# One core, two layers with PEER experts: the first layer's prompt tiles gather u and v rows together and weigh them two pairs at a time

## The chip, the cores and the metric

One core of one Trainium2 chip. The metric is the device time of one launch in microseconds. Three runs of the kernel before gave 2403.67, 2404.98 and 2408.53, median 2404.98.

## The reference

Two layers over two streams: 128 sample tokens (8 x 16) and 256 prompt tokens, D = 1024. In each layer

```
x += gate1 * W_out [ poolmix(zA) | chunk-gMLP(zU, zV) | diff-attn(zQ, zK, zVV) ],  z = W_in h
q = hf @ w_pq;  scores against 2 x 128 sub keys for each of 8 heads;  top 16 of each, top 16 of their 256 sums
a = einsum('tkd,td->tk', u_tab[ei], hx)          # 128 experts of each token
w = gt * gelu(a)
x += gate2 * einsum('tk,tkd->td', w, v_tab[ei])
```

The u and v tables hold 16384 rows of 1024 float32 (4 KB) each for a layer. For each of the 6 x 128 tokens (two layers of three tiles) 128 rows of u and 128 of v are fetched, which is most of all bytes moved.

## The kernel before, in words

**Units and tiles.** Work comes in four units: n = 0 the sample stream in layer 0, 1 the prompt stream in layer 0, 2 and 3 the same in layer 1. A tile is 128 tokens, so there are tiles 0 (unit 0), 1 and 2 (unit 1), 3 (unit 2), 4 and 5 (unit 3). A unit has a front: norm, 18 chunks of in-projection, pool, gMLP and attention, 8 chunks of out-projection (512 KB of weights each), a second norm, 16 chunks of query projection with key scores and top-k (576 KB each), and for each tile a last top-k that gives the experts' indices and gates. Then follow its tiles' experts.

**The experts.** In HBM a row of u and its row of v lie side by side, 8 KB. An indirect gather on POOL brings one row for each of 128 tokens, one token in a partition. For most tiles (TURNED) the u rows of all 128 experts come first, 4 KB each: DVE multiplies each with the tokens' h and sums (`dot`, L869 to L878), h standing in PSUM banks 0 and 1 (`tokens`, L1301). After 128 of them ACT takes the gelu of the whole tile (`gelu`, L562), DVE multiplies by the gates (`weights`, L881), PE turns them (`turn_weights`, L1324), and ACT spreads them into Wd (`diagonals`, L583). Then the v rows come and PE weighs four at a time in four column quarters of 128x32 (`batch`, L1348 to L1361). For this order of tokens the indices are turned too (`turn_indices`, L1313). FUSED tiles (4 and 5) fetch u and v with one gather of 8 KB (a pair, L492): DVE makes the dot, ACT gelu, gate and a diagonal matrix (`weigh_diagonal`, L569 to L581), PE multiplies the v half by it, 128x128, two halves of 512 columns, each in two records (`weigh_one`, L1332 to L1346).

**What sets the order.** ORDER (L112 to L124) lists all gathers by hand; each has a position. In layer 0 it is u0, v0 mixed at its end with u1, u1 and u2 mixed with v1, v1, v2; in layer 1 u3, v3 and the pairs of tiles 4 and 5. POOL issues in this order (L476 to L502) into a ring of NR = 18 slots of 4 KB (a pair takes two), after the holder of the slot has been released: a u row by its dot, a v row by its batch, a pair by its weighing. Every engine walks the same list with its own `gathers(to)` (ACT L536, DVE L851, PE L1278) and makes its row work up to a position. `tick(n, k)` calls it ahead of step k of front n, at `tick_at(n, k)` (L158): the steps are spread by weights (COST) over SPAN[n], a stretch of positions. So on each engine, in its own order, row work up to a position, a front's step, row work up to the next position. In a projection step u the DVE makes the dots, then top-k of step u - 1 (L1091 to L1098); PE its row work, the product of step u (L1574) and the scores of u - 1 (L1563); ACT the copies of both. Front 2 runs at positions 385 to 751, beside u1, u2 and v1; front 3 at 772 to 1128, beside u3, v3.

**Row work and outputs.** At the end of a tile ACT copies the sum to SBUF (`outputs`, L591), PE turns it (`turn_outputs`, L1364), DVE adds it to x (`y_residual`, L886).

Of the kernel before, what the change touches and what calls it, by code (L numbers as in the profile page):

```python
# [42 lines left out]
C_ID, C_ONE, C_BLK, C_MP, C_MS, C_IOTA, C_SEL, C_CNT = 0, 128, 256, 384, 512, 640, 768, 804  # L43
# [43 lines left out]
NR = 18  # L87
# [48 lines left out]
SIZE = [2 if kind == "f" else 1 for kind, n in ORDER]  # L136
# [52 lines left out]
def build(nc, a, o):  # L189

    ctx = ExitStack()
    with ctx:
# [28 lines left out]
        eF = own("eF", [P])  # L221
        cT = own("cT", [KD, 32])
# [71 lines left out]
        ysb = [hg[g][:].rearrange("p k n -> p (k n)")[:, 0:D] for g in range(2)]  # L294
# [1411 lines left out]
```

## Time and profile before

| | us |
|---|---|
| median of 3 runs (2403.67 to 2408.53) | 2404.98 |
| the profiled execution's own time | 2407.72 |
| its span | 2405.9 |
| busy: PE, DVE, ACT, POOL | 1548.9, 1380.2, 441.2, 1253.7 |
| mean granted TensorE clock | 0.839 |

The profile is of one execution of its own; the lines of the page and of the trace are in microseconds from the start of its span. In a timeline the bracket at the end of a row is the idle time of that engine just before, and what ended it. A row `x4` stands for four records of one line that follow each other; its length is from the first start to the last end. L numbers are lines of the kernel.

### The profile page before, as it was taken

Reading aid. Unit: us, or ns where it says so; the run is one execution under the profiler, and the core shown is the slowest. Engines: PE = TensorE matmul, PEld = TensorE weight load, DVE = VectorE, ACT = ScalarE, POOL = GpSimd, SP = SyncE. Lnnn points to the kernel's source line nnn. Section 1 sums busy time; section 2 is a strip of 40 time slices with the busy share of each in tenths; the row PEclk is TensorE's granted clock in tenths of the full one; section 3 lists DMA queues with packets and bytes.
Section 4 is the critical chain, followed back from the end, with each engine's and each line's share of the span. In section 5 each row is a group of like instructions: output and inputs, shape, how many; then the busy total and the mean of one; then the engine's idle time right before and its main releaser. Section 6 shows DMA issues by size and latency. Waiting matters only on the chain.

```text
span 2405.9 us, 22712 instructions
## 1 busy us (share of the span) xinstructions
PE 1548.9 (64%) x7578; PEld 840.8 (35%) x7578; DVE 1380.2 (57%) x3240; ACT 441.2 (18%) x1328; POOL 1253.7 (52%) x1345
## 2 busy tenths in 40 slices
PE   4978857785300264545665594589577777777777
PEld 2646745551000242213331183456122223322222
DVE  1227999635599945545315288934545557544444
ACT  1122311210000010100100021121033333333333
POOL 2111656656776665675667764755743334333332
PEclk8988878898655587667888796799899998999999
DMA  9998999999999999999999999999999999999997
GB/s 377 390 418 288 399 409 402 409 409 409 409 409 402 369 393 409 409 409 410 409 409 409 409 409 408 390 410 409 408 420 420 420 420 406 420 420 420 420 420 327
DMA packets 223435, 969.19 MB, mean 403 GB/s; under 512 B 25716, under 2 KB 26740, under 8 KB 184280
## 3 DMA queue, kind: packets, MB, share of 16 engines
q0 software_dynamic: 191104, 850.51, 87.8%
q1 hardware_dynamic: 32208, 117.22, 12.6%
q8 instruction: 62, 1.02, 0.2%
q14 instruction: 53, 0.43, 0.0%
q10 hardware_dynamic: 8, 0.01, 0.0%
HBM read 962.38 MB, written 5.27 MB: 402 GB/s over the span
## 4 chain that ended last, share of the span: by engine, by line
DMA 41%; DVE 24%; PE 21%; POOL 6%; issue 5%; ACT 2%; SPq 1%; POOLq 0%; DVEq 0%; ACTq 0%
DMA pair<-in_uv,eU 19%; DVE ring L878 14%; DMA ring<-in_uv,eV 11%; DMA ring<-in_uv,eU 8%; PE ps L1574 5%; PE ps L1360 5%; POOL ring L501 4%; PE ps L1343 4%; DMA wring<-in_win 2%; POOL ring L496 2%; PE ps L1406 2%; DVE pair L878 2%; DMA wring<-in_wpq 1%; PE ps L1242 1%; PE ps L1546 1%
## 5 line engine op out<-in xcount | busy, mean ns | idle before, releaser
L878 DVE CUSTOM_DVE_ANT_0 ring<-ring,ps 128x1024 f32<-128x1024 f32 x512 | 598.8, 1217 | 263.1 <-DMA ring<-in_uv,eU 162.2
L501 POOL DMA_INDIRECT ring<-in_uv,eV x512 | 489.9, 957 | 299.9 <-PE ps L1360 164.0
L496 POOL DMA_INDIRECT ring<-in_uv,eU x512 | 487.2, 952 | 251.9 <-DVE adot L878 131.4
L1343 PE MATMUL ps<-pair,dg 128*128 128x512 f32 x1024 | 498.1, 615 | 139.3 <-ACT dg L508 139.2
L1360 PE MATMUL ps<-ring,Wd 128*32 128x512 f32 x2048 | 329.9, 777 | 321.0 <-DMA ring<-in_uv,eV 316.5
L878 DVE CUSTOM_DVE_ANT_0 pair<-pair,ps 128x1024 f32<-128x1024 f32 x256 | 311.7, 1221 | 334.6 <-DMA pair<-in_uv,eU 294.8
L492 POOL DMA_INDIRECT pair<-in_uv,eU x256 | 243.8, 952 | 393.3 <-PE ps L1343 372.4
L1343 PEld LDWEIGHTS ps<-pair,dg 128*128 128x128 f32 x1024 | 178.4, 191 | 457.6 <-issue 457.6
L1360 PEld LDWEIGHTS ps<-ring,Wd 128*32 128x32 f32 x2048 | 70.8, 129 | 511.8 <-issue 507.5
L1574 PE MATMUL ps<-h,wring 128*128 128x128 f32 (+1 forms) x1024 | 193.3, 345 | 25.1 <-ACT h L622 14.1
L1574 PEld LDWEIGHTS ps<-h,wring 128*128 128x128 f32 x1024 | 162.9, 201 | 85.6 <-issue 55.3
L1406 PE MATMUL ps<-h,wring 128*128 128x128 f32 (+1 forms) x768 | 143.6, 348 | 34.2 <-ACT h L622 12.3
L1091 DVE MAX8 sv<-sc 128x8 f32<-128x128 f32 x160 | 40.6, 287 | 200.2 <-ACT sc L508 198.5
L1406 PEld LDWEIGHTS ps<-h,wring 128*128 128x128 f32 x768 | 126.7, 206 | 58.6 <-issue 39.6
L575 ACT ACTIVATE adot<-adot 128x1 f32<-128x1 f32 x256 | 51.8, 202 | 434.0 <-DVE adot L878 434.0
L471 POOL DMA_DIRECT2D wada<-in_wada x42 | 22.4, 534 | 178.0 <-PE ps L1242 178.0
L1546 PE MATMUL ps<-h,wring 128*128 128x128 f32 (+1 forms) x512 | 98.7, 353 | 18.0 <-ACT rs L512 14.5
L508 ACT ACTIVATE dg<-cst,adot 128x128 f32<-128x128 f32 x256 | 102.7, 401 | 18.7 <-PE ps L1343 10.8
L1546 PEld LDWEIGHTS ps<-h,wring 128*128 128x128 f32 x512 | 84.2, 206 | 44.4 <-ACT rs L512 17.0
L1321 PE MATMUL ps<-cst,eF 128*128 128x128 f32 x4 | 1.6, 388 | 120.7 <-DVE eU L1205 120.7
L508 ACT ACTIVATE adot<-adot,gate 128x1 f32<-128x1 f32 x256 | 75.4, 294 | 8.3
L1410 PEld LDWEIGHTS ps<-wring,h 128*128 128x128 f32 x576 | 67.2, 195 | 6.8 <-issue 5.3
(216 smaller groups left out, 1235.9 us busy)
## 6 DMA issues: line engine op xcount, KB each, us to landing
wada<-in_wada POOLq DMA_DIRECT2D x42, 1024.0 KB, 13.7
wring<-in_win SPq DMA_DIRECT2D x72, 512.0 KB, 7.2
wring<-in_wpq SPq DMA_DIRECT2D x64, 576.0 KB, 7.3
wring<-in_wout SPq DMA_DIRECT2D x32, 512.0 KB, 7.6
ring<-in_uv,eU POOLq DMA_INDIRECT x512, 13.6
ring<-in_uv,eV POOLq DMA_INDIRECT x512, 14.4
wada<-in_wada SPq DMA_DIRECT2D x6, 1024.0 KB, 13.6
wring<-in_ckT SPq DMA_DIRECT2D x8, 512.0 KB, 6.7
```

Of the source, the lines that this page charges most:

```text
L492: g.indirect_dma_start(pair[SLOT[p] // 2][:], None, a["uv"], bass.IndirectOffsetOnAxis(ap=eU[t % 3][:, i:i + 1], axis=0)).then_inc(ld_r[SL ...
L496: g.indirect_dma_start(ring[SLOT[p]][:], None, one_row, bass.IndirectOffsetOnAxis(ap=eU[t % 3][:, i:i + 1], axis=0)).then_inc(ld_r[SLOT[p] ...
L501: g.indirect_dma_start(ring[SLOT[p]][:], None, one_row, bass.IndirectOffsetOnAxis(ap=eV[t % 3][:, tok:tok + 1], axis=0)).then_inc(ld_r[SLO ...
L508: return act.activation(dst, src, ACT.Copy, **k)
L575: step(act.activation(one, one, ACT.Gelu), f_gelu)
L878: nc.vector.tensor_tensor_reduce(row, row, ps[:, 0:2, :].rearrange("p b d -> p (b d)"), 1.0, 0.0, ALU.mult, ALU.add, adot[t % 3][:, k:k + ...
L1343: ins = mm(ps[:, Y_BANK[t] + half, :], dg[f % NDG][:], pair[SLOT[p] // 2][:, D + half * 512:D + (half + 1) * 512], start=(i == 0), stop=(i ...
L1360: ins = mm(ps[QUAD * q:QUAD * q + QUAD, 2 + half, :], Wd[:, QUAD * q + c, :], ring[SLOT[at4[q]]][:, half * 512:(half + 1) * 512], start=(c ...
L1406: ins = mm(ps[:, 4 + u % 2, 0:N], weight("z", u, k), h[:, k, :], start=(k == 0), stop=(k == KD - 1))
L1410: ins = mm(ps[:, 4 + u % 2, i * P:(i + 1) * P], h[:, k, i * P:(i + 1) * P], weight("z", u, k), start=(k == 0), stop=(k == KD - 1))
L1546: ins = mm(ps[:, 4 + c % 2, 0:N], weight("out", c, k), h[:, k, :], start=(k == 0), stop=(k == KD - 1))
L1574: ins = mm(ps[:, 4 + u % 2, 0:N], weight("pq", u, k), h[:, k, :], start=(k == 0), stop=(k == KD - 1))
```

## The change

Tiles 1 and 2 (HALVED) become pairs of a new kind "h", so the order of layer 0 is u0, v0, 128 pairs of tile 1, 128 of tile 2, and there are 1024 positions in place of 1280. Two pairs are handled at once: ACT makes the gelu of two columns, two gate products and two copies of 64 columns into one diagonal buffer (`halved_diagonals`), and PE multiplies in quarters of 64x64, half the tokens of one pair in each (`weigh_two`), into four PSUM banks. The two halves are put together at the end of the tile by products with a stacked identity, C_I2 (`turn_halved`), and added in two steps (`y_residual`). The h of tiles 1, 2 and 3 (HROW) is copied by ACT from bank 7 to SBUF (`token_rows`), and their dots read it there. The gelu, weights, turns and diagonal copies of whole tiles go for tiles 1 and 2. A table for the exponential is loaded ahead of each use after a gelu (`log_exp`). The ring has 20 slots, the descriptor scratch is set to 4096, and an index constant shrinks from 128 to 16 columns. Front 1 runs to position 232 (was 209), the experts of tile 2 to 296, front 2 from 297 to 500, front 3 from 520 to 744. In front 2 the out-projection steps lie at 394, 396, 399, 402, 404, 407, 409 and 412, the 16 projection steps from 420 to 469, three or four positions apart.

```diff
-C_ID, C_ONE, C_BLK, C_MP, C_MS, C_IOTA, C_SEL, C_CNT = 0, 128, 256, 384, 512, 640, 768, 804
+C_ID, C_ONE, C_BLK, C_MP, C_MS, C_IOTA, C_I2, C_SEL, C_CNT = 0, 128, 256, 384, 512, 640, 656, 720, 756
...
-NR = 18
+NR = 20
...
-TURNED = tuple(t for t in range(TILES) if t not in FUSED)
+HALVED = (1, 2)
+HROW = (1, 2, 3)
+TURNED = tuple(t for t in range(TILES) if t not in FUSED + HALVED)
 TI = {t: i for i, t in enumerate(TURNED)}
 FI = {t: i for i, t in enumerate(FUSED)}
+HI = {t: i for i, t in enumerate(HALVED)}
 NDG = 3
+KIND = tuple("f" if t in FUSED else "h" if t in HALVED else "u" for t in range(TILES))
 
 ORDER = []
 for _l in range(DEPTH):
     _t = 3 * _l
-    if _l:
-        ORDER += rows("u", _t, 0, P) + rows("v", _t, 0, P) + rows("f", _t + 1, 0, P) + rows("f", _t + 2, 0, P)
-        continue
-
-    ORDER += rows("u", _t, 0, P) + rows("v", _t, 0, HEAD) + mixed(rows("v", _t, HEAD, P), rows("u", _t + 1, 0, P - HEAD))
-    ORDER += rows("u", _t + 1, P - HEAD, P) + rows("u", _t + 2, 0, LAG) + mixed(rows("u", _t + 2, LAG, P), rows("v", _t + 1, 0, P - LAG))
-    ORDER += rows("v", _t + 1, P - LAG, P)
-    ORDER += rows("v", _t + 2, 0, P)
+    ORDER += rows("u", _t, 0, P) + rows("v", _t, 0, P)
+    ORDER += rows(KIND[_t + 1], _t + 1, 0, P) + rows(KIND[_t + 2], _t + 2, 0, P)
 END = len(ORDER)
 AT = {e: p for p, e in enumerate(ORDER)}
-FIRST_OF = {t: AT["f" if t in FUSED else "u", t * P] for t in range(TILES)}
+FIRST_OF = {t: AT[KIND[t], t * P] for t in range(TILES)}
 TOK_AT = {p: t for t, p in FIRST_OF.items()}
 GELU_AT = {AT["u", t * P + P - 1] + 1: t for t in TURNED}
 WT_AT = {AT["v", t * P]: t for t in TURNED}
-OUT_AT = {AT["f" if t in FUSED else "v", t * P + P - 1] + 1: t for t in range(TILES)}
-RES_AT = {p + (3 if t < TILES - 1 else 0): t for p, t in OUT_AT.items()}
-RES_OF = {t: p for p, t in RES_AT.items()}
+OUT_AT = {AT["v" if t in TURNED else KIND[t], t * P + P - 1] + 1: t for t in range(TILES)}
+
+HALF_AT = {}
+RES_AT = {}
+for _p, _t in OUT_AT.items():
+    if _t in HALVED:
+        HALF_AT[_p + (4, 1)[HI[_t]]] = _t
+        RES_AT[_p + (3, 5)[HI[_t]]] = _t, 0
+        RES_AT[_p + (4, 7)[HI[_t]]] = _t, 1
+    else:
+        RES_AT[_p + (1, None, None, 3, 3, 0)[_t]] = _t, 1
+RES_OF = {t: p for p, (t, half) in RES_AT.items() if half}
+TWICE = HALVED + (TILES - 1,)
...
-SPAN = ((0, 0), (0, FIRST_OF[T0[1]] - LEAD), (AT["u", 2 * P] + 1, FIRST_OF[3] - 17), (RES_OF[2] + 1, FIRST_OF[T0[3]] - LEAD))
+SECOND = {1: FIRST_OF[1] + 40, 3: FIRST_OF[5] - LEAD}
+SPAN = ((0, 0), (0, FIRST_OF[T0[1]] - LEAD), (SECOND[1] + 1, FIRST_OF[3] - 12), (RES_OF[2] + 1, FIRST_OF[T0[3]] - LEAD))
 
 
 def tick_at(n, k):
     a, b = SPAN[n]
     last = T_EXP + 8
     if k >= last:
-        t = T0[n] + 1
-        return b + LEAD + (FIRST_OF[t] - LEAD - b - LEAD) * (k + 1 - last) // 8
+        return b + LEAD + (SECOND[n] - b - LEAD) * (k + 1 - last) // 8
...
+            def log_exp():
+
+                if gelu_set[0]:
+                    act.preload_act_table_set(LOG_EXP)
+                gelu_set[0] = False
...
-                if t < T0[UNITS - 1]:
-                    act.preload_act_table_set(LOG_EXP)
+                act.preload_act_table_set(LOG_EXP)
+
+            def token_rows(t):
+
+                for half in range(2):
+                    act.wait_ge(htok_pe, tokens_before(t) + half + 1)
+                    if half == 0 and t > HROW[0]:
+                        act.wait_ge(u_dot, t * P)
+                    copy(hrow[:, half * 512:half * 512 + 512], ps[:, 7, :]).then_inc(hrow_done, 1)
+
+            def halved_diagonals(m):
+
+                t, i = m // P, m % P - 1
+                f = (HI[t] * P + i) // 2
+                act.wait_ge(u_dot, m + 1)
+                two = adot[t % 3][:, i:i + 2]
+                step(act.activation(two, two, ACT.Gelu), f_gelu)
+                gelu_set[0] = True
+                if i == 0:
+                    act.wait_ge(sel_done, t + 1)
+                for c in range(2):
+                    one = adot[t % 3][:, i + c:i + c + 1]
+                    ins = copy(one, one, scale=gate[t % 3][:, i + c:i + c + 1])
+                step(ins, f_gelu)
+                if f >= NDG:
+                    act.wait_ge(h_pe, f - NDG + 1)
+                for c in range(2):
+                    ins = copy(dg[f % NDG][:, 64 * c:64 * c + 64], cst[:, C_I2:C_I2 + 64], scale=adot[t % 3][:, i + c:i + c + 1])
+                ins.then_inc(h_diag, 1)
...
+                if t in HALVED:
+                    for r in range(2):
+                        copy(ysb[1][:, r * D:(r + 1) * D], ps[:, 2 * r:2 * r + 2, :].rearrange("p b d -> p (b d)")).then_inc(y_ev, 1)
+                    return
                 if t < TILES - 1:
-                    copy(ysb[int(t % 3 > 0)], ps[:, Y_BANK[t]:Y_BANK[t] + 2, :].rearrange("p b d -> p (b d)")).then_inc(y_ev, 1)
+                    copy(ysb[int(t % 3 > 0)][:, 0:D], ps[:, Y_BANK[t]:Y_BANK[t] + 2, :].rearrange("p b d -> p (b d)")).then_inc(y_ev, 1)
                     return
...
+                if k == 0 and t in HROW:
+                    dve.wait_ge(hrow_done, 2 * (HROW.index(t) + 1))
+                elif k == 0:
+                    dve.wait_ge(htok_pe, tokens_before(t + 1))
                 row_loaded(dve, p)
-                row = pair[SLOT[p] // 2][:, 0:D] if ORDER[p][0] == "f" else ring[SLOT[p]][:]
-                nc.vector.tensor_tensor_reduce(row, row, ps[:, 0:2, :].rearrange("p b d -> p (b d)"), 1.0, 0.0,
+                row = ring[SLOT[p]][:] if ORDER[p][0] == "u" else pair[SLOT[p] // 2][:, 0:D]
+                h_rows = hrow[:] if t in HROW else ps[:, 0:2, :].rearrange("p b d -> p (b d)")
+                nc.vector.tensor_tensor_reduce(row, row, h_rows, 1.0, 0.0,
                                                ALU.mult, ALU.add, adot[t % 3][:, k:k + 1]).then_inc(u_dot, 1)
...
+            def y_residual(t, half):
+
+                dve.wait_ge(y_pe, turns(t) + (half if t in HALVED else 0) + 1)
                 m = mods[t // 3]
                 row = 5 * KD
                 x = xg[int(t % 3 > 0)]
+                if t in HALVED:
+                    cols = slice((t % 3 - 1) * P, (t % 3) * P)
+                    for k in range(4 * half, 4 * half + 4):
+                        ins = stt(x[:, k, cols], ps[:, 7, k % 4 * P:(k % 4 + 1) * P], m[:, row + k, 0:1], x[:, k, cols], ALU.mult, ALU.add)
+                    step(ins, y_add)
+                    return
...
-                    if TOK_AT.get(p, 0) in FUSED:
+                    if TOK_AT.get(p, 0):
                         tokens(TOK_AT[p])
-                    if p in OUT_AT:
+                    if p in OUT_AT and OUT_AT[p] in HALVED:
+                        turn_halved(OUT_AT[p], 0)
+                    elif p in OUT_AT:
                         turn_outputs(OUT_AT[p])
+                    if p in HALF_AT:
+                        turn_halved(HALF_AT[p], 1)
                     if p in WT_AT:
                         turn_weights(WT_AT[p])
-                    if TOK_AT.get(p, 0) and TOK_AT[p] not in FUSED:
-                        tokens(TOK_AT[p])
                     if p < END and ORDER[p][0] == "f":
                         weigh_one(p)
+                    if p < END and ORDER[p][0] == "h" and ORDER[p][1] % 2:
+                        weigh_two(p)
...
+                if t in HROW:
+                    for half in range(2):
+                        bank_free()
+                        for k in range(4):
+                            ins = nc.tensor.transpose(ps[:, 7, k * P:(k + 1) * P], hg[g][:, 4 * half + k, cols], idn)
+                        ins.then_inc(htok_pe, 1)
+                        turned[2] += 1
+                    return
...
+            def weigh_two(p):
+
+                m = ORDER[p][1]
+                t, i = m // P, m % P - 1
+                f = (HI[t] * P + i) // 2
+                if i == 0:
+                    pe.wait_ge(y_ev, turns(t))
+                    pe.wait_ge(y_add, 1)
+                row_loaded(pe, p - 1)
+                row_loaded(pe, p)
+                pe.wait_ge(h_diag, f + 1)
+                for half in range(2):
+                    for c in range(2):
+                        for r in range(2):
+                            rs_ = slice(64 * r, 64 * r + 64)
+                            ins = mm(ps[64 * c:64 * c + 64, 2 * r + half, :], dg[f % NDG][rs_, 64 * c:64 * c + 64],
+                                     pair[SLOT[p - 1 + c] // 2][rs_, D + half * 512:D + (half + 1) * 512],
+                                     start=(i == 0), stop=(i == P - 2), tile_position=(64 * r, 64 * c))
+                ins.then_inc(h_pe, 1)
+
+            def turn_halved(t, half):
+
+                if half == 0:
+                    pe.wait_ge(y_ev, turns(t + 1))
+                bank_free()
+                for k in range(4 * half, 4 * half + 4):
+                    for r in range(2):
+                        out = ps[:, 7, k % 4 * P + 64 * r:k % 4 * P + 64 * r + 64]
+                        ins = mm(out, ysb[1][:, r * D + k * P:r * D + (k + 1) * P], cst[:, C_I2:C_I2 + 64], start=True, stop=True)
+                ins.then_inc(y_pe, 1)
+                turned[3] = turns(t) + half + 1
...
-    c[:, C_IOTA:C_IOTA + P] = i[None, :]
+    c[:, C_IOTA:C_IOTA + TOPK] = i[None, :TOPK]
+    c[:, C_I2:C_I2 + 64] = i[:, None] % 64 == i[None, :64]
...
-    nc = bacc.Bacc("TRN2", target_bir_lowering=False, num_devices=1)
+    nc = bacc.Bacc("TRN2", target_bir_lowering=False, num_devices=1, dynamic_dma_scratch_size=4096)
```

## Rows read from the trace of the kernel before

**Rows 1.** The page: span, bandwidth in 40 slices, GB/s moved.

```profile
span 2405.9 us, 22712 instructions
GB/s 377 390 418 288 399 409 402 409 409 409 409 409 402 369 393 409 409 409 410 409 409 409 409 409 408 390 410 409 408 420 420 420 420 406 420 420 420 420 420 327
```

**Rows 2.** Windows: busy us of each engine, granted clock, DMA share, GB/s.

```profile
1290.00:1350.00 60.00, 31.72 (x193) 7.22 (x193) 8.12 (x10) 0.28 (x1) 45.35 (x49) 0.83 1.03 409
2100.00:2160.00 60.00, 46.63 (x96) 16.23 (x96) 29.50 (x48) 20.92 (x71) 22.21 (x24) 1.00 1.01 420
860.00:1290.00 430.00, 242.59 (x1639) 125.06 (x1631) 195.34 (x483) 31.76 (x97) 272.74 (x288) 0.74 1.03 409
1364.00:1557.00 193.00, 117.98 (x607) 99.46 (x600) 171.25 (x310) 37.02 (x90) 117.47 (x125) 0.76 1.02 403
```

**Rows 3.** The page, costliest groups: count, busy us, mean ns, idle before and its releaser.

```profile
L1360 PE MATMUL ps<-ring,Wd 128*32 128x512 f32 x2048 | 329.9, 777 | 321.0 <-DMA ring<-in_uv,eV 316.5
...
L492 POOL DMA_INDIRECT pair<-in_uv,eU x256 | 243.8, 952 | 393.3 <-PE ps L1343 372.4
```

**Rows 4.** Timeline of a steady stretch of fused pairs: start us, length us, engine, instruction.

```profile
2049.04 1.22 DVE L878 CUSTOM_DVE_ANT_0 pair<-pair,ps 128x1024 f32<-128x1024 f32 x1 [1.26 <-DMA pair<-in_uv,eU]
...
2050.54 0.29 ACT L508 ACTIVATE adot<-adot,gate 128x1 f32<-128x1 f32 x1
2050.87 0.40 ACT L508 ACTIVATE dg<-cst,adot 128x128 f32<-128x128 f32 x1
...
2051.41 1.96 PE L1343 MATMUL ps<-pair,dg 128*128 128x512 f32 x4 [0.54 <-ACT dg L508]
2051.54 1.22 DVE L878 CUSTOM_DVE_ANT_0 pair<-pair,ps 128x1024 f32<-128x1024 f32 x1 [1.27 <-DMA pair<-in_uv,eU]
```

**Rows 5.** Timeline of two projection steps of front 2 beside single v rows.

```profile
1158.72 3.24 PE L1360 MATMUL ps<-ring,Wd 128*32 128x512 f32 x16 [8.30 <-DMA ring<-in_uv,eV]
...
1164.10 1.92 PE L1360 MATMUL ps<-ring,Wd 128*32 128x512 f32 x16
...
1165.95 2.05 PE L1574 MATMUL ps<-h,wring 128*128 128x128 f32 x16
...
1170.16 0.28 DVE L1094 FIND_INDEX8 si<-sv,sc 128x8 uint32<-128x128 f32 x1
```

**Rows 6.** Timeline of an out-projection step of front 2.

```profile
1072.70 3.84 PE L1546 MATMUL ps<-h,wring 128*128 128x128 f32 x32
...
1075.12 0.29 DVE L1080 TENSOR_TENSOR x<-x,resid 128x128 f32<-128x128 f32 x1
```

**Rows 7.** Timeline of POOL around the experts step of tile 5, beside fused pairs.

```profile
1985.55 2.27 POOL L492 DMA_INDIRECT pair<-in_uv,eU  x1 [1.82 <-PE ps L1343]
1997.01 0.94 POOL L492 DMA_INDIRECT pair<-in_uv,eU  x1 [9.20 <-PE ps L1343]
```

**Rows 8.** Timeline of DVE after that step.

```profile
1990.61 1.22 DVE L878 CUSTOM_DVE_ANT_0 pair<-pair,ps 128x1024 f32<-128x1024 f32 x1
...
1991.76 1.22 DVE L878 CUSTOM_DVE_ANT_0 pair<-pair,ps 128x1024 f32<-128x1024 f32 x1
...
1998.12 1.22 DVE L878 CUSTOM_DVE_ANT_0 pair<-pair,ps 128x1024 f32<-128x1024 f32 x1 [0.57 <-DMA pair<-in_uv,eU]
```

**Rows 9.** Timeline of the logits step of front 2.

```profile
964.53 1.22 DVE L878 CUSTOM_DVE_ANT_0 ring<-ring,ps 128x1024 f32<-128x1024 f32 x1 [1.33 <-DMA ring<-in_uv,eU]
...
976.32 2.29 DVE L1051 TENSOR_REDUCE st<-lg 128x8 f32<-128x2048 f32 x1
```

**Rows 10.** Timeline of POOL's issues beside a DVE operation on two SBUF operands.

```profile
747.73 2.29 DVE L1194 TENSOR_TENSOR eq<-taf,iob 128x2048 bf16<-128x2048 bf16 x1
748.32 2.52 POOL L496 DMA_INDIRECT ring<-in_uv,eU  x1 [0.30 <-issue]
```

**Rows 11.** The same beside a dot whose second operand is in PSUM.

```profile
1059.22 1.22 DVE L878 CUSTOM_DVE_ANT_0 ring<-ring,ps 128x1024 f32<-128x1024 f32 x1 [1.33 <-DMA ring<-in_uv,eU]
1059.26 0.94 POOL L501 DMA_INDIRECT ring<-in_uv,eV  x1 [0.31 <-issue]
```

More of the change, by code:

```diff
@@ L127, with turns @@
 WT_AT = {AT["v", t * P]: t for t in TURNED}
-OUT_AT = {AT["f" if t in FUSED else "v", t * P + P - 1] + 1: t for t in range(TILES)}
-RES_AT = {p + (3 if t < TILES - 1 else 0): t for p, t in OUT_AT.items()}
-RES_OF = {t: p for p, t in RES_AT.items()}
+OUT_AT = {AT["v" if t in TURNED else KIND[t], t * P + P - 1] + 1: t for t in range(TILES)}
[10 more added lines that the diff above has]
+TWICE = HALVED + (TILES - 1,)
+def turns(t):
+    return sum(2 if s in TWICE else 1 for s in range(t))
 Y_BANK = (2, 2, 2, 2, 4, 2)
@@ L133 @@
 Y_FREE = (None, None, None, None, None, 3)
-SIZE = [2 if kind == "f" else 1 for kind, n in ORDER]
+SIZE = [2 if kind in "fh" else 1 for kind, n in ORDER]
 BASE = [sum(SIZE[:p]) for p in range(END)]
@@ L221, in build @@
         eF = own("eF", [P])
+        hrow = own("hrow", [D])
         cT = own("cT", [KD, 32])
@@ L293, in build @@
         mpart = [at(f"mpart{s}", [512], G0 + 61440 + s * 2048) for s in range(2)]
-        ysb = [hg[g][:].rearrange("p k n -> p (k n)")[:, 0:D] for g in range(2)]
+        ysb = [hg[g][:].rearrange("p k n -> p (k n)") for g in range(2)]
         assert here[0] <= nc.sbuf_usable_end, (here[0], nc.sbuf_usable_end)
@@ L357, in loaded, with tokens_before @@
             eng.wait_ge(ld_w[W_SLOT[w]], 16 * W_LOADS[w])
+        def tokens_before(t):
+            return sum(2 if s in HROW else 1 for s in range(t))
         def row_loaded(eng, p):
@@ L486, in _ @@
                         weighed(g, m // P, m % P // 4)
+                    elif before == "h":
+                        halved(g, m)
                     else:
                         summed(g, m)
-                if kind == "f":
+                if kind in "fh":
                     if i == 0:
@@ L855, in gathers @@
                         weights(WT_AT[p])
-                    if p < END and ORDER[p][0] in "uf":
+                    if p < END and ORDER[p][0] in "ufh":
                         dot(p)
                     if p in RES_AT:
-                        y_residual(RES_AT[p])
+                        y_residual(*RES_AT[p])
                 at_[0] = max(at_[0], to)
@@ L1273, in _, with bank_free @@
             at_ = [0]
-            turned = [0, 0]
+            turned = [0, 0, 0, 0]
+            def bank_free():
+                if turned[0]:
+                    pe.wait_ge(ev_done, turned[0])
+                if turned[1]:
+                    pe.wait_ge(wd_done, turned[1])
+                if turned[2]:
+                    pe.wait_ge(hrow_done, turned[2])
+                if turned[3]:
+                    pe.wait_ge(y_add, turned[3])
             def gathers(to):
                 for p in range(at_[0], to):
-                    if TOK_AT.get(p, 0) in FUSED:
+                    if TOK_AT.get(p, 0):
                         tokens(TOK_AT[p])
-                    if p in OUT_AT:
+                    if p in OUT_AT and OUT_AT[p] in HALVED:
+                        turn_halved(OUT_AT[p], 0)
+                    elif p in OUT_AT:
                         turn_outputs(OUT_AT[p])
+                    if p in HALF_AT:
+                        turn_halved(HALF_AT[p], 1)
                     if p in WT_AT:
                         turn_weights(WT_AT[p])
-                    if TOK_AT.get(p, 0) and TOK_AT[p] not in FUSED:
-                        tokens(TOK_AT[p])
                     if p < END and ORDER[p][0] == "f":
                         weigh_one(p)
+                    if p < END and ORDER[p][0] == "h" and ORDER[p][1] % 2:
+                        weigh_two(p)
                     if p < END and ORDER[p][0] == "v" and ORDER[p][1] % 4 == 3:
@@ L1302, in tokens @@
             def tokens(t):
+                g = int(t % 3 > 0)
+                cols = slice((t % 3 - 1) * P * g, (t % 3 - 1) * P * g + P)
+                if t in HROW:
[6 more added lines that the diff above has]
+                    return
                 if t:
                     pe.wait_ge(u_dot, t * P)
[L1306 to L1307 removed]
                 for k in range(KD):
@@ L1326, in turn_weights @@
                 pe.wait_ge(w_done, TI[t] + 1)
-                pe.wait_ge(ev_done, turned[0])
-                if turned[1]:
-                    pe.wait_ge(wd_done, turned[1])
+                bank_free()
                 nc.tensor.transpose(ps[:, 7, 0:P], adot[t % 3][:], idn).then_inc(w_pe, 1)
```

48 lines of the change are left out of this document (26 added, 22 removed).

## The prediction

> **What bounds the kernel now.** I read the page's bandwidth line first, then four windows, then the groups and waits, then single timelines. The bandwidth line [rows 1] stands at 409 GB/s over single rows and at 420 over pairs, in nearly every slice from the sixth on. The windows [rows 2] say that nothing else is near its limit while the transfers are: over single v rows (1290 to 1350) POOL is busy 45 of 60 us, over pairs (2100 to 2160) PE is busy 47 of 60, and both have a DMA share of about 1.0. So from about 300 us on the end is set by bytes over rate, unless some engine stays behind for longer than the row slots can cover. The groups show who waits for whom: v batches on PE wait for the DMA alone (316.5 of 321.0 us), and POOL's pair gathers for the PE product that frees their slots [rows 3].
>
> **The gain: pairs land faster than rows.** A single row is 128 x 4 KB = 524,288 bytes, at 409 GB/s 1.282 us [rows 2]. A pair is 1,048,576 bytes, at 420 GB/s 2.497 us; the dots of the steady stretch start 2.50 apart [rows 4]. So a pair costs 0.067 less than its two rows, and 256 pairs (tiles 1 and 2) make **-17 us**. That is the whole gain to be had while bytes over rate is the bound: the bytes stay the same, and what goes from POOL (256 issues), PE (the turned indices and weights) and ACT (two large diagonal copies) was beside the transfers [rows 2].
>
> **The loss: front 2 moves from loose rows into a closed loop.** Before, front 2 lies at positions 385 to 751 beside u1, u2 and v1; after, at 297 to 500, beside pairs of tiles 1 and 2. Before, PE's row work needs only a landing [rows 3], since the weights of a whole tile are ready before its first v row, and ACT has almost no row work there (32 of 430 us busy, [rows 2]). After, at each step of the front the DVE first makes its dots, ACT makes gelu, gate and diagonals from the last dot, PE weighs with them, then PE makes the step's product, ACT copies it, and the DVE's top-k or residual waits for that; DVE's next dots stand behind it. Each step is one trip round this loop, with nothing overlapped.
>
> A projection step, in order:
> - dots: the 15 gaps from 420 to 469 hold 49 pairs, 3.27 each, at 1.14 (one is 1.22, but back to back they start 1.15 apart, 1990.61 to 1991.76, and five of them 1.14, [rows 8]): 3.73
> - last dot's end to the weighing: for one pair 2049.04 + 1.22 = 2050.26 to 2051.41, 1.15 [rows 4]. For two, one more gate copy (0.29) and half of one more diagonal copy (a copy of 128 columns is 0.40, two of 64 somewhat more): 1.6
> - the weighing to the start of the product: eight matmuls of 512 columns in four quarters. No row shows them. The nearest is the v batch, four column quarters side by side, 1164.10 to 1165.95, 1.85 at the full clock [rows 5]; the same group is 3.24 on a step at the low one. I take 1.85; one after the other it would be twice that (case D)
> - product start to end of the top-k: 1165.95 to 1170.44, 4.49 [rows 5].
>
> That sums to 11.67. In about half the steps the last pair is even and not weighed yet, which saves half a dot (0.57) on the mean: **11.1**. The DMA wants for the same step 3.27 x 2.497 = 8.17, and 576 KB of weights at 409 GB/s, 1.44: 9.61. Over 15 gaps the loop is 166.5 and the supply 144.2, so it falls behind by 22 us. The granted clock in front 2 was 0.74 on the mean [rows 2]; at 0.8 the PE parts (1.85 + 2.05 + 0.4) grow by 1.1 a step and the lag is 38; at half clock throughout it is 70. I take **+30**, between the first two: a weighing at full clock and one at the low clock stand side by side in the same stretch [rows 5].
>
> An out-projection step: 18 pairs over seven gaps, 18 x 1.14 = 20.5; per gap 1.6 + 1.85 + product 1.92 (two of them are 3.84, [rows 6]) + 0.79 for the residual (the first product ends at 1072.70 + 1.92 = 1074.62, the residual at 1075.41) - 0.57, i.e. 5.59, 39.1 in all: 59.6. Supply: 18 x 2.497 + 7 x 512 KB (1.28 each) = 53.9. Lag 6 at full clock, 15 at 0.74: **+9**.
>
> Isolated steps. At the logits step the DVE had no dot from 965.75 to 978.64, 12.9 us [rows 9]; with ACT's exponentials behind it before the next gelu, PE's product behind that, the slots come back some 20 us apart. What the ring covers is read from the experts step of tile 5: DVE's dots resume after it at 1990.61 [rows 8], POOL issues at 1985.55 and then at 1997.01 [rows 7], and still the dots are back at the pairs' 2.5 us cadence at 1998.12 with only 0.57 of idle [rows 8]: a gap of 11.5 between issues cost nothing with nine pairs. Ten pairs add 2.5, so 14. The logits step then loses 6, and the start of tile 2 with its new h and the turned halves about as much: **+12** (ends 5 and 25). The same cover pays once toward the run of projection steps: **-9**.
>
> The u rows of tile 3 beside front 3: DVE is busy 171 of 193 us there [rows 2], and the dots now read h from SBUF. A POOL issue begun during a DVE operation on two SBUF operands ended 0.82 after that operation (750.02 to 750.84, [rows 10]), while beside a PSUM dot it takes its usual 0.94 [rows 11]. With 0.30 to the next issue that is 1.12 after each dot, less than a row's 1.28: one issue a dot, cost 0. If an issue waits on average for half a dot (0.57 + 0.82 + 0.30 = 1.69) in three quarters of the cases, the mean is 1.58, 0.30 over 1.28 for 128 rows: 38. I take **+8**, nearer to the low end, as the rows give one issue a dot. The Trainium skill (SBUF — State Buffer, "SBUF: two separate sides") calls this an "exclusive lock, not a bandwidth split", in which the loser is blocked for the whole of the other's instruction; were POOL held by every dot in that way, the sum would be 2468 in place of 2438 (case C). The trace agrees so far as the issue ends only after the operation. In the pair stretch POOL needs one issue in 2.5 us and two dots are 2.28, so there it is 0.
>
> At nothing: h copied to SBUF by halves (beside the ring; in isolated steps above), the table loads of ACT for each change between gelu and exponential (in the isolated steps), two more slots (in the cover), a smaller descriptor area (no row shows it; a gain is excluded, a loss is open). If any of them is not covered, it adds to the +12.
>
> **Sum.** -17 + 30 + 9 + 12 - 9 + 8 = **+33** on the profiled execution's own 2407.7, 2440.7. That execution is 2.7 above the median of the runs shown (2404.98), so against the median: **2438**.
>
> **Rivals.**
> - A, the sum above, chance 0.60, with 2412 to 2490 as its own range (low: 22 + 6 + 5 - 9 - 17 = +7; high: 38 + 15 + 25 - 9 - 17 + 38 = +90, of which I take 85).
> - B, on the other side: the loop is hidden. If the DVE runs its dots ahead in the steps that need less than their share and the ten pairs absorb the rest, the loop never empties the DMA queue, and only the -17 is left: 2388. It decides at the 9.61 us of a step: if the trip is under that (say a weighing of 1 us and a shorter ACT chain), the bytes bound again. For it: the ring did cover 11.5 us once [rows 7]; against: it covers once, not 15 times in a row. 0.28.
> - C, POOL is bound by the dots in tile 3's u rows, each issue begun during a dot waiting for its end: +38 in place of +8, 2468. For it: the 2.52 of [rows 10]; against: one issue a dot still fits. 0.04.
> - D, the two quarters that write the same output partitions run one after the other: weighing 3.8 in place of 1.85, +1.9 in 22 steps: 2480. For it: no row has two row halves at once; against: the column quarters of [rows 5] do run together. 0.04.
> - E, the loop falls behind by no more than the gain, 17 us, and the time is 2400 to 2410: 0.04.
>
> **Numbers.** What a measurement of this kernel can tell from no change is about 0.2%, 5 us. Faster by more: B, 0.28. Same: E, 0.04. Slower: A, C, D, 0.68. The likeliest is A: 2438. Cases of both signs matter, so the range goes from a little under B, 2384, to 2490, where A's high end, C and D lie.
>
> **What would show it.** Right: DMA share under 1 and under 400 GB/s in windows over front 2's projection and out steps; DVE's top-k waiting for ACT's copy and POOL waiting for the new weighing by more than 10 us at a time there; 420 GB/s in the pairs beside no front. Wrong: 420 GB/s held through the projection steps and dots waiting for landings (B), weighings of 3.8 us at a full clock (D), POOL issues of 1.5 us and more in tile 3's u rows (C).

## The result and the profile after

The changed kernel takes 2487.55 us (median of 6 runs, 2483.28 to 2491.66), the kernel before in the same session 2406.47 (6 runs): ratio 1.034, 95% interval 1.033 to 1.035. It is slower by 81 us; 33 were forecast. Its profiled execution took 2490.72, with a span of 2488.9.

The page of the changed kernel: span, bandwidth in 40 slices of 62.2 us, and three groups (count, busy us, mean ns, idle before and its releaser).

```profile
span 2488.9 us, 25408 instructions
GB/s 379 392 417 301 409 409 410 409 409 410 417 392 369 418 417 354 352 314 348 316 322 359 418 363 408 344 384 409 409 416 420 420 420 419 421 420 419 420 420 324
...
L518 POOL DMA_INDIRECT pair<-in_uv,eU x512 | 521.7, 1019 | 928.7 <-PE ps L1465 473.8
...
L1465 PE MATMUL ps<-pair,dg 64*64 64x512 f32 x2048 | 340.1, 808 | 321.9 <-ACT dg L534 319.0
...
L956 DVE CUSTOM_DVE_ANT_0 pair<-pair,hrow 128x1024 f32<-128x1024 f32 x256 | 305.0, 1223 | 181.1 <-DMA pair<-in_uv,eU 139.0
```

The bandwidth line answers to that of [rows 1]. From the sixteenth slice (933 us) to the twenty-second it is at 314 to 359 where it was at 409: that is front 2 from the logits to the last projection step. Three later slices, 363, 344 and 384, lie in tile 3's u rows beside front 3 or at their edge. Elsewhere the pairs run at 416 to 421, but for 392 and 369 in the slices from 684 to 809 us, with the experts of tile 2 and the first norm.

Windows over four stretches of the changed kernel: out-projection steps, projection steps, pairs beside the last top-k, tile 3's u rows (busy us of PE, PEld, DVE, ACT and POOL, granted clock, DMA share, GB/s):

```profile
1045.40:1121.60 76.20, 47.42 (x256) 24.67 (x256) 25.31 (x51) 13.60 (x52) 18.61 (x20) 0.73 0.86 333
1140.80:1331.50 190.70, 108.28 (x704) 55.13 (x696) 84.17 (x229) 39.77 (x157) 48.79 (x52) 0.79 0.83 320
1345.00:1375.00 30.00, 15.38 (x96) 4.17 (x96) 20.02 (x64) 8.03 (x33) 17.78 (x15) 0.83 1.01 415
1437.00:1640.00 203.00, 126.47 (x624) 108.68 (x624) 180.69 (x324) 40.30 (x95) 165.62 (x119) 0.75 0.97 367
```

In the third the transfers bound, as in the pairs of [rows 2]. In the first two no engine is busy for two thirds of the time, and the DMA is not full either (share 0.86 and 0.83): each waits for another. Waits in the projection steps (us in total, times, longest):

```profile
POOL pair L518 <- PE ps L1465: 135.9, 18, 10.2
...
DVE sv L1175 <- ACT sc L534: 103.8, 15, 10.3
PE ps L1465 <- ACT dg L534: 86.4, 16, 7.5
```

One trip round the loop, from the timeline of the changed kernel (start, length, engine, instruction, idle before):

```profile
1204.67 0.29 DVE L1175 MAX8 sv<-sc 128x8 f32<-128x128 f32 x1 [7.03 <-ACT sc L534]
...
1206.51 1.22 DVE L956 CUSTOM_DVE_ANT_0 pair<-pair,hrow 128x1024 f32<-128x1024 f32 x1
...
1209.95 1.22 DVE L956 CUSTOM_DVE_ANT_0 pair<-pair,hrow 128x1024 f32<-128x1024 f32 x1
1210.37 0.33 PEld L1465 LDWEIGHTS ps<-pair,dg 64*64 64x64 f32 x8 [6.24 <-issue]
1210.40 5.31 PE L1465 MATMUL ps<-pair,dg 64*64 64x512 f32 x32 [6.07 <-ACT dg L534]
...
1211.21 0.20 ACT L621 ACTIVATE adot<-adot 128x2 f32<-128x2 f32 x1 [0.96 <-DVE adot L956]
...
1214.30 0.94 POOL L518 DMA_INDIRECT pair<-in_uv,eU  x1 [8.94 <-PE ps L1465]
...
1215.64 2.05 PE L1708 MATMUL ps<-h,wring 128*128 128x128 f32 x16
...
1217.95 0.28 ACT L534 ACTIVATE sc<-ps 128x128 f32<-128x128 f32 x1
...
1218.26 0.29 DVE L1175 MAX8 sv<-sc 128x8 f32<-128x128 f32 x1 [7.09 <-ACT sc L534]
...
1220.11 1.23 DVE L956 CUSTOM_DVE_ANT_0 pair<-pair,hrow 128x1024 f32<-128x1024 f32 x1
```

Read it downward: DVE's top-k, four dots back to back (the fourth at 1209.95), ACT's gelu of the last two pairs at 1211.21, PE's two weighings from 1210.40 until the product starts at 1215.64 (one entry of 32 records; the granted clock was 0.50, 1.2 GHz, over the first, to 1213.80, and 1.00, 2.4 GHz, over the second), the product, ACT's copy, and DVE's next top-k after 7 us of idling; then the next dots. POOL stood for 8.94 us for the weighing's slots. The dots of 1206.51 and 1220.11 are one step apart: 13.6 us for four pairs and 576 KB, for which the DMA wants 4 x 2.497 + 1.44 = 11.4.

By the dots' start times, position by position, against an estimate of bytes over rate (2.497 us a pair, weights at 409 GB/s), the 805 us from the first pair's dot (632.9) to tile 3's first dot (1437.5) fall behind so:

| stretch of front 2 | took | supply | behind | forecast |
|---|---|---|---|---|
| tile 2's experts and first norm (46 pairs) | 126.3 | 115.0 | +11 | in +12 |
| in-projection, maps (49) | 137.0 | 143.7 | -7 | 0 |
| logits, turns (29) | 95.0 | 85.7 | +9 | in +12 |
| start of tile 2, attention norm (14) | 54.3 | 35.1 | +19 | in +12 |
| out-projection (18) | 76.2 | 56.4 | +20 | +9 |
| between (8) | 19.2 | 21.4 | -2 | 0 |
| projection (49) | 190.7 | 142.7 | +48 | +30 |
| last top-k, end (43) | 106.0 | 109.9 | -4 | 0 |
| cover of the ring | | | none left | -9 |
| sum (of the unrounded terms) | | | +95 | +42 |

From tile 3's first dot to tile 4's there are 399.4 us, before 383.9: +15.5, forecast +8. The first pair's issue comes 7.9 us earlier than the same position's before (611.3, before 619.1), which was not forecast. With -17 for the pairs that is 95 + 15.5 - 7.9 - 17 = 86; the spans differ by 83.

### The profile page after: what moved, and what is told of

Its sections match the earlier page's. It is cut to its first block, busy times and chain, and to the rows that moved or that the text cites. A ratio compares the mean times of both kernels' runs of the same rounds, so it can differ in the third digit from the quotient of the medians.

```text
span 2488.9 us, 25408 instructions
## 1 busy us (share of the span) xinstructions
PE 1711.7 (69%) x8646; PEld 906.2 (36%) x8646; DVE 1384.6 (56%) x3236; ACT 627.2 (25%) x1988; POOL 1098.4 (44%) x1089
## 4 chain that ended last, share of the span: by engine, by line
DMA 37%; PE 26%; DVE 17%; POOL 8%; ACT 6%; issue 5%; SPq 1%; POOLq 0%; DVEq 0%; ACTq 0%
DMA pair<-in_uv,eU 24%; PE ps L1465 9%; DMA ring<-in_uv,eV 8%; POOL ring L522 6%; DVE ring L956 5%; PE ps L1708 5%; DVE pair L956 5%; PE ps L1445 3%; PE ps L1494 2%; DMA wring<-in_win 2%; ACT dg L534 2%; POOL ring L527 2%; DMA ring<-in_uv,eU 2%; PE ps L1540 1%; DMA wring<-in_wpq 1%
## 5 line engine op out<-in xcount | busy, mean ns | idle before, releaser
L518 POOL DMA_INDIRECT pair<-in_uv,eU x512 | 521.7, 1019 | 928.7 <-PE ps L1465 473.8
L1465 PE MATMUL ps<-pair,dg 64*64 64x512 f32 x2048 | 340.1, 808 | 321.9 <-ACT dg L534 319.0
L956 DVE CUSTOM_DVE_ANT_0 pair<-pair,hrow 128x1024 f32<-128x1024 f32 x256 | 305.0, 1223 | 181.1 <-DMA pair<-in_uv,eU 139.0
L522 POOL DMA_INDIRECT ring<-in_uv,eU x256 | 297.3, 1161 | 120.4 <-issue 63.7
L527 POOL DMA_INDIRECT ring<-in_uv,eV x256 | 246.7, 964 | 133.4 <-PE ps L1494 68.1
L1465 PEld LDWEIGHTS ps<-pair,dg 64*64 64x64 f32 x2048 | 99.3, 174 | 512.7 <-issue 512.3
L1494 PE MATMUL ps<-ring,Wd 128*32 128x512 f32 x1024 | 144.2, 688 | 76.8 <-DMA ring<-in_uv,eV 76.8
L1708 PEld LDWEIGHTS ps<-h,wring 128*128 128x128 f32 x1024 | 157.5, 195 | 75.8 <-issue 46.6
L534 ACT ACTIVATE dg<-cst,adot 128x64 f32<-128x64 f32 (+1 forms) x512 | 177.8, 371 | 24.6 <-PE ps L1445 10.8
L956 DVE CUSTOM_DVE_ANT_0 ring<-ring,hrow 128x1024 f32<-128x1024 f32 x128 | 150.2, 1222 | 21.4 <-DMA ring<-in_uv,eU 12.4
L956 DVE CUSTOM_DVE_ANT_0 ring<-ring,ps 128x1024 f32<-128x1024 f32 x128 | 148.2, 1216 | 0.9
L1680 PEld LDWEIGHTS ps<-h,wring 128*128 128x128 f32 x512 | 85.3, 209 | 49.5 <-ACT rs L547 15.5
## 6 DMA issues: line engine op xcount, KB each, us to landing
wada<-in_wada POOLq DMA_DIRECT2D x42, 1024.0 KB, 15.5
wada<-in_wada SPq DMA_DIRECT2D x6, 1024.0 KB, 13.6
```

The source lines that it names most:

```text
L518: g.indirect_dma_start(pair[SLOT[p] // 2][:], None, a["uv"], bass.IndirectOffsetOnAxis(ap=eU[t % 3][:, i:i + 1], axis=0)).then_inc(ld_r[SL ...
L522: g.indirect_dma_start(ring[SLOT[p]][:], None, one_row, bass.IndirectOffsetOnAxis(ap=eU[t % 3][:, i:i + 1], axis=0)).then_inc(ld_r[SLOT[p] ...
L527: g.indirect_dma_start(ring[SLOT[p]][:], None, one_row, bass.IndirectOffsetOnAxis(ap=eV[t % 3][:, tok:tok + 1], axis=0)).then_inc(ld_r[SLO ...
L534: return act.activation(dst, src, ACT.Copy, **k)
L956: nc.vector.tensor_tensor_reduce(row, row, h_rows, 1.0, 0.0, ALU.mult, ALU.add, adot[t % 3][:, k:k + 1]).then_inc(u_dot, 1)
L1465: ins = mm(ps[64 * c:64 * c + 64, 2 * r + half, :], dg[f % NDG][rs_, 64 * c:64 * c + 64], pair[SLOT[p - 1 + c] // 2][rs_, D + half * 512:D ...
```

## The experiments

In each the kernel before ran on the same chip, at 2405.6 to 2406.2. Theory 1 is the closed loop of the forecast; theories 2 and 3 stand in the first expectation.

**The top-k one step later** (DVE only, front 2 only):

```diff
                 for u in range(2 * PH):
                     tick(n, T_PQ + u)
-                    if u:
-                        topk(u - 1)
+                    late = int(n == 2)
+                    if u > late:
+                        topk(u - 1 - late)
...
+                if n == 2:
+                    topk(2 * PH - 2)
                 topk(2 * PH - 1)
```

> The changed kernel with the DVE's top-k of front 2 made one projection step later (the same work, in another place of DVE's order). Theory 1, the closed loop: DVE waits at each step for a product that waits for DVE's own last dot; the 49 pairs of the projection steps took 190.7 us against a supply of 142.7. With the top-k a step behind nothing in the loop waits on DVE, so they take 143 to 158 and the time falls by 33 to 48 us, to 2440 to 2455. Theory 2, PE and ACT themselves are too slow at the low clock (weighings of 3.7 us and products of 2.7): the steps stay at 11 us and more, and the time falls by at most 20 us. Theory 3, the ring of 20 slots is too short for pairs beside a front: no change within 5 us.

Measured: 2443.56 (4 runs), ratio 1.0145 (1.0122 to 1.0168), 44 us less than the change. The projection stretch took 144.1 us. Its window and waits:

```profile
1142.00:1286.00 144.00, 94.11 (x704) 51.70 (x696) 85.44 (x228) 38.33 (x157) 58.56 (x52) 0.94 0.98 404
```

```profile
POOL pair L518 <- PE ps L1468: 80.4, 25, 10.2
...
DVE pair L956 <- DMA pair<-in_uv,eU: 45.9, 33, 2.5
...
DVE sv L1175 <- ACT sc L534: 10.2, 4, 3.7
```

DVE's wait for ACT's copy is 10.2 us in place of 103.8, and its dots wait for landings again. The same work of PE takes 94.1 us busy in place of 108.3, at a granted clock of 0.94 in place of 0.79. Theory 2 falls: once PE no longer waits in the loop, the same work is faster by itself.

**The residual later as well** (DVE's residual of out-projection step c at step c + 1, ACT's square at c + 2; DVE's part is shown):

```diff
                 row = 2 * KD
-                for c in range(KD):
-                    tick(n, T_OUT + c)
+                def residual(c):
                     dve.wait_ge(wo_pe, KD * n + c + 1)
...
+                for c in range(KD):
+                    tick(n, T_OUT + c)
+                    late = int(n == 2)
+                    if c >= late:
+                        residual(c - late)
+                if n == 2:
+                    residual(KD - 1)
```

> As the run before, and also the residual of each out-projection step of front 2 one step later on DVE, and its square two steps later on ACT. Theory 1: the out-projection steps (76.2 us for 18 pairs, supply 56.4) fall to 57 to 63 as well, so a further 13 to 19 us, 2421 to 2442. Theory 2: a further 0 to 5 us. Theory 3: no change.

Measured: 2426.99 (4 runs), ratio 1.0079 (1.0063 to 1.0096), 16.6 less than the run before. The stretch took 59.1 us; its window:

```profile
1041.00:1100.00 59.00, 41.01 (x308) 22.45 (x300) 26.08 (x52) 14.10 (x57) 28.24 (x24) 0.93 0.95 385
```

**Tile 3's h in PSUM** (`HROW = (1, 2)`, and PE waits for tile 2's banks):

> The changed kernel with tile 3's h in PSUM again, as in the kernel before, so that its 128 dots have one operand in SBUF; one wait for tile 2's banks is added. If the gather issues on POOL were held by those dots (mean 1376 ns, before 943), they fall to about 945 and the stretch from the first dot of tile 3 to the first of tile 4 falls from 399.4 us to 384 to 388 (before 383.9): 10 to 15 us less, 2472 to 2477, minus some 3 us given back by the wait at the start. If the 15 us come from elsewhere in front 3 (its steps lie otherwise), the time stays within 4 us.

Measured: 2463.73 (4 runs), ratio 1.0238 (1.0221 to 1.0255), 24 less. From tile 3's first dot to tile 4's: 383.3 us. The other 8 us lie in front 2, whose stretch is 796.8 us in place of 804.6. Its code is the same; its parts differ between kernels that leave this code alone (the out-projection stretch is 72.9 here, 76.2 in the change, 69.4 with 18 slots), and why is not shown. **The reverse in the kernel before**, h of tile 3 copied to SBUF and read there, and nothing else moved but the descriptor scratch, which is set to 8192:

> The kernel before with tile 3's h copied to SBUF (one copy of ACT more) and its 128 dots reading it there, nothing else but a scratch of 8192. If those dots hold POOL's issues by themselves, the u gathers beside them go from 943 ns to about 1375 and the time grows by 10 to 18 us, 2416 to 2424. If it needs the changed order or pairs, it stays within 4 us of before (the copy adds 1 to 2).

Measured: 2416.74 (5 runs), ratio 1.0054 (1.004 to 1.0067), 11 slower; from tile 3's first dot to tile 4's 394.7 us in place of 383.9. The scratch is no likely cause: 4096 with two more slots made the same kernel faster, as shown below. POOL's groups beside those dots, in four kernels: the change, tile 3's h back in PSUM, the kernel before, the kernel before with h in SBUF.

```profile
L522 POOL DMA_INDIRECT ring<-in_uv,eU x116 | 162.3, 1399 | 36.8 <-issue 35.1 <-DVE adot L956 1.7
```

```profile
L522 POOL DMA_INDIRECT ring<-in_uv,eU x117 | 110.7, 946 | 62.6 <-DVE adot L956 38.9 <-issue 23.6
```

```profile
L496 POOL DMA_INDIRECT ring<-in_uv,eU x113 | 106.6, 943 | 72.0 <-DVE adot L878 53.4 <-issue 18.6
```

```profile
L498 POOL DMA_INDIRECT ring<-in_uv,eU x110 | 155.2, 1411 | 35.6 <-issue 32.9 <-DVE adot L886 2.7
```

An issue takes 1.4 us on the mean beside dots with two SBUF operands and 0.94 beside the others, in both kernels. Three issues in the timeline of the change:

```profile
1455.08 1.22 DVE L956 CUSTOM_DVE_ANT_0 ring<-ring,hrow 128x1024 f32<-128x1024 f32 x1
1455.12 1.99 POOL L522 DMA_INDIRECT ring<-in_uv,eU  x1 [0.30 <-issue]
...
1459.87 1.28 DVE L1005 TENSOR_TENSOR h<-x,rs 128x1024 f32<-128x1024 f32 x1 [3.57 <-ACT rs L548]
1459.90 0.94 POOL L522 DMA_INDIRECT ring<-in_uv,eU  x1 [0.30 <-issue]
...
1461.14 1.97 POOL L522 DMA_INDIRECT ring<-in_uv,eU  x1 [0.30 <-issue]
```

The first ends at 1457.11, 0.81 after the dot (1456.30), as in [rows 10]. The second, begun 0.03 after a product of two SBUF tensors of front 3, was not held, and the product took 1.28. The third, 0.06 into the other half of that product, was held. Some dots with h in SBUF let an issue through in the same way: the one begun at 1465.69, 0.04 into a dot, took 0.94, and the dot 1.29 in place of 1.22. So it is not the kind of operation that decides. In the traces of the four kernels above, an issue let through had begun within about 0.04 us of the operation's start, or so near its end that there was no wait to see; later ones were held, and at 0.04 itself both occur.

**18 slots** (`NR = 18` in the change):

> The changed kernel with 18 slots in place of 20. Theory 1: inside the loop the ring is never what is waited for on the mean, only the isolated steps lose about 2.5 us each more, so 5 to 15 us slower, 2492 to 2503. Theory 3: the loop is limited by the ring, 9 pairs in place of 10 make the steps a tenth longer: 25 us slower and more, 2512 and above.

Measured: 2492.66 (4 runs), ratio 1.0367 (1.035 to 1.0385), 5 more than the change; the projection stretch is 190.7 us as before to the tenth. Theory 3 falls: the ring does not set the loop's pace. **20 slots and the small scratch in the kernel before:**

> The kernel before with 20 slots and the smaller descriptor scratch alone. In it the ring is limited by the transfers, so both together should do nothing that can be measured: within 4 us. If the smaller scratch slows the issues or the transfers, it shows here as 5 us and more.

Measured: 2402.29 (10 runs), ratio 0.9985 (0.9975 to 0.9994): 3.4 us faster. At position 256 its issues are 5.9 us ahead of before, so much of the 7.9 not forecast comes with the longer ring and the smaller scratch, part of it only because two more rows are under way.

**PE kept busy:**

```diff
                 for u in range(2 * PH):
+                    if n == 2 and u >= 2:
+                        pe.wait_ge(q2_ev, 2 * PH * n + u - 1)
+                        for _ in range(4):
+                            mm(ps[:, 4 + u % 2, :], idn, cst[:, 0:512], start=True, stop=True)
                     tick(n, T_PQ + u)
```

> The changed kernel with four needless products of 512 columns on PE ahead of each projection step's row work from the third step of front 2 on, in the time in which PE waits for the diagonals (some 6 us a step), into the bank that the step's product then overwrites. Theory: in the closed loop PE idles about half of each step, the clock falls, and each step's first weighing takes 3.4 to 3.7 us where 1.85 was estimated. Kept busy, its weighings fall to about 1.9 us and the step from 12.7 to 10.5 to 11.5 us; the time falls by 18 to 32 us, to 2456 to 2470. Rival: the weighing is long for another reason (its operands come late), then it stays at 3.4 us and more and the time stays or grows.

Measured: 2472.31 (4 runs), ratio 1.0289 (1.0268 to 1.031), 15 less, short of the 18 to 32. Between the profiled executions, 20.7 apart, the projection stretch gives 8.2 (182.5 us, 12.2 a step, where 10.5 to 11.5 were expected); 7.1 lie in the out-projection, which the edit does not touch. Three weighings of this run on PE (the second entry holds two) and the window:

```profile
1182.23 1.95 PE L1465 MATMUL ps<-pair,dg 64*64 64x512 f32 x16 [1.49 <-ACT dg L534]
...
1194.75 5.36 PE L1465 MATMUL ps<-pair,dg 64*64 64x512 f32 x32 [2.64 <-ACT dg L534]
```

```profile
1129.00:1312.00 183.00, 145.63 (x816) 71.87 (x808) 84.63 (x229) 39.76 (x157) 48.85 (x52) 0.93 0.87 337
```

The weighing of 1182.23 is 1.95, about as estimated; the granted clock was 1.00 there, and 0.93 over the window. The weighings from 1194.75 began after 2.64 us of idling and were not all at that speed (0.60 from 1194.70 to 1198.00). So the low clock was a part of it, but less than expected: from the end of the last dot to the product the mean falls from 3.91 to 3.26, and the rest of the trip stays. Waiting, not PE's speed, was the larger part: the top-k one step later took 46.6 us off this stretch.

**Other weights for the steps** (the loop stays closed):

```diff
+THIRD = [8] + [2] * ZN + [5] + [8, 8, 10, 10, 20, 6] + [6] * KD + [8] + [6] * (2 * PH) + [2] * 8
...
-    cost = FIRST if n == 1 else COST[:last]
+    cost = FIRST if n == 1 else THIRD if n == 2 else COST[:last]
```

> The changed kernel with other weights for the steps of front 2 alone: in-projection 2 in place of 4, out-projection 6 for 4, projection 6 for 5, experts 2 for 6, so that out-projection steps have 4.3 pairs each in place of 2.6 and projection steps 4.4 in place of 3.3. The loop stays closed. Theory 1: a projection step is 8.45 us plus 1.147 a pair (12.2 with 3.27), so 13.5 against a supply of 12.4, lag 23 in place of 48; an out-projection step 7.94 plus 1.147 a pair, 12.9 against 12.0, lag 6 in place of 20; some 10 are given back where the in-projection and the experts have less room: 20 to 40 us faster, 2448 to 2468. Were the loss one of clock or ring without regard to where the steps lie, less than 10.

Measured: 2471.19 (4 runs), ratio 1.0277 (1.0261 to 1.0293), 16 less, short of the 20 to 40. The projection stretch is 26 behind (66 pairs, 211.4 for 185.3), the out-projection 14 (100.3 for 86.5), and the in-projection, now with 30 pairs in place of 49, is 10 behind where it was 7 ahead. Spreading moves the loss; it does not open the loop.

**Together.** The two late steps and tile 3's h in PSUM:

> Both late steps of the second run and tile 3's h in PSUM of the third in one kernel. If the two losses are separate, the gains add: 2427 less 16 to 24 us, 2403 to 2411. If the gather issues in tile 3's stretch only moved a wait that the late start of front 3 hides, less than 8 us.

Measured: 2408.66 (10 runs), ratio 1.0008 (0.9998 to 1.0017), 79 less than the change where the two gains apart make 84: they add, nearly. What remains shows at the start of tile 2, on DVE in the change:

```profile
1007.46 1.22 DVE L956 CUSTOM_DVE_ANT_0 pair<-pair,hrow 128x1024 f32<-128x1024 f32 x1 [7.61 <-ACT hrow L534]
...
1020.03 1.12 DVE L1151 SCALAR_TENSOR_TENSOR h<-ps,par,rs 128x128 f32<-128x128 f32 x4 [9.04 <-ACT rs L548]
...
1031.26 1.12 DVE L973 SCALAR_TENSOR_TENSOR x<-ps,mods,x 128x128 f32<-128x128 f32 x4 [6.54 <-PE ps L1478]
```

Three waits of 7.6, 9.0 and 6.5 us within five pairs: for the new h, for the attention norm, for the second half of tile 1's output. **These spread out** (`HALF_AT` + 10 for + 4, `RES_AT` + 6 and + 14 for + 3 and + 4, DVE 6 and ACT 3 positions later at the norm):

> As the run before, with the work at the start of tile 2 spread out: the two halves of tile 1's output are turned and added over 14 positions in place of 4, ACT's and DVE's part of the attention norm come 3 and 6 positions later. There DVE stood for 7.7, 9.0 and 6.5 us in a row, and 14 pairs took 47 to 54 us against a supply of 35. If these waits in a row outlast the ring, the stretch falls to 37 to 42 us and the time by 6 to 14. If only the first wait (the new h in SBUF) counts, by less than 4.

Measured: 2396.15 (6 runs), ratio 0.9962 (0.995 to 0.9975); the 14 pairs take 35.2 us. **The norms and the logits later too:**

> The seventh run with the same remedy at the other steps of front 2 at which DVE or ACT stands for a product: the two norms (DVE 5 pairs later, ACT 3) and the logits (DVE 4 pairs later, ACT 6). Pairs 256 to 362 still lag the supply by 6.6, 6.7 and 5.8 us there. If each is a wait in a row of the same kind, the time falls by a further 4 to 12 us, to 2384 to 2392; if the lag is DVE's own blocks of work (experts of tile 2, 8.8 us), which a later place does not shorten, by less than 4.

Measured: 2385.43 (5 runs), ratio 0.992 (0.9906 to 0.9933). It beats both kernels: 20 us under the one before, 102 under the change. Windows over the pairs of tiles 1 and 2, the change and this run (here without the first 9 us):

```profile
633.00:1437.00 804.00, 472.75 (x3107) 217.48 (x3107) 422.02 (x907) 223.38 (x774) 281.14 (x260) 0.78 0.92 369
```

```profile
640.00:1348.00 708.00, 446.25 (x3078) 207.97 (x3079) 417.31 (x894) 218.66 (x762) 280.61 (x259) 0.83 1.01 413
```

Nearly the same bytes at 413 GB/s in place of 369, with the fetch by pairs, the quarters and nearly the same busy time on every engine.

## Why the prediction was right or wrong

The direction and the mechanism were right, the size was not: +81 in place of +33. The sum that gave 2438 had five terms too small, and a gain of 8 at the start was missing. That the time, 2487.55, still lies under the range's end of 2490 is luck: the end counts 38 for tile 3's u rows, which did not come, and that made room for the other terms.

- **What bounds, and the gain of the pairs:** right. Where no front lies beside them the pairs run at 415 to 421 GB/s, 2.50 apart, and the last run, which has the fetch and little of the waits, is 20 faster than before, where 17 were worked out and the longer ring with the small scratch gives 3.4.
- **The closed loop:** right, shown by the first two runs, which only move DVE's part a step later (in the second also ACT's square) and take 61 of the 81 us away.
- **The size of a projection step failed.** Forecast 11.1 and with the allowance for the clock +30, measured 12.71 on the mean and +48. The dots were right (3.73; 3.83) and so was product to top-k (4.49; 4.46 in 12 of 16 steps). Last dot to product was 3.91, not 2.88 (without the second product, which follows the first with no dots between): the term "I take 1.85" for the weighing was the row at the full clock [rows 5], but the loop itself lets PE idle 5 to 6 us before each step's first weighing, and that then takes 3.3 to 3.7; a second one in the same step takes 1.90. That makes 15 over the 15 gaps. The allowance held 8 of them: "between the first two" was too low, as the forecast's own figure for a clock of 0.8 was 38 and the clock was 0.79. The two outer steps make 7 more, which had no term, as the first waits for the second norm (10.1 from product to dot). The "70" for half clock throughout does not come out of the forecast's sum, which gives 22 + 15 x 4.3 = 87; nothing rests on it. The out-projection step, +20 in place of +9, was mis-sized in the same way, by its trip of 7.9 without dots in place of 5.6:

```profile
1092.82 3.69 PE L1465 MATMUL ps<-pair,dg 64*64 64x512 f32 x16 [4.58 <-ACT dg L534]
...
1096.44 2.65 PE L1680 MATMUL ps<-h,wring 128*128 128x128 f32 x16
```

- **The cover of -9 failed.** It was taken once more after the start of tile 2, which had lost 19 in spite of it; from there on only 2 and 4 us are won back.
- **The isolated steps failed in size:** +12 was 6 for the logits, worked out from one row, and as much again for the start of tile 2. There were five of them, in three stretches, together +39 (11, 9 and 19), with 7 won back in the in-projection. The experts of tile 2 and the norms had no term. The largest, the start of tile 2, is three waits in a row: the new h and the turned halves were thought of, the attention norm between them was not.
- **Tile 3's u rows:** +15.5 in place of +8, between the ends given. The low end (one issue a dot at no cost) does not hold: an issue took 1.40 on the mean, 1.70 with the 0.30 to the next. The 38 of case C did not come either, although its mechanism did, with 1.70 in place of its 1.58: it set this against a row's 1.28, but beside front 3's weights a row took 1.56 even before (197.8 us from tile 3's first dot to its last). The Trainium skill's rule (SBUF — State Buffer, "SBUF: two separate sides") is that of a DVE operation with two SBUF inputs and a GpSimd one that reads SBUF, whichever starts first gets the shared ports for its whole length and the other is blocked. The trace agrees with the issue at 1455.12, which began 0.04 after the dot and ended 0.81 after its end. The issue at 1459.90 fits only if it got ahead of the product, which began 0.03 before it by the profile; that the product took longer speaks for that, but the start times cannot show it.
- **The rivals:** B did not hold, D is excluded (a weighing of two pairs took 1.95 at a granted clock of 1.00, 16 records), C came in its mechanism and not in its price. The start, -8, was not forecast.

## What to carry to other kernels

When work that only waited for landings gets a producer on the engine that also consumes the step's product, draw the whole trip across the engines and its order in each queue: if an engine's next issue waits for a result that hangs on its own last one, nothing overlaps, however idle all engines look. Moving the consumer one step later cost nothing here and took the trip out of the path. In such a loop, take the prices of a starved engine from rows at the low clock, not from the best row.

## What was not expected of the hardware

- The granted clock follows the waits: the same PE work took 108.3 us busy at 0.79 in the closed loop and 94.1 at 0.94 with the top-k later.
- 128 dots with a second SBUF operand lengthen POOL's issues from 0.94 to 1.40 us on the mean and cost 11 us in a kernel changed in nothing else but the descriptor scratch. An issue that began within about 0.04 us of such an operation's start could pass (0.94), and a dot then took 1.26 to 1.30 in place of 1.22.
- Two more slots with a smaller descriptor scratch gave 3.4 us (0.9985, 0.9975 to 0.9994) in a kernel in which the ring seemed to cover everything; which of the two was not tried.
